# Prompt and samples as two streams through each layer of a hybrid diffusion step

## The chip, the cores and the metric

The kernel runs on one core of a Trainium2 chip. The metric is the device time of one execution in microseconds: 3137.42 us before (median of 3 runs, 3128.87 to 3143.71).

## The reference, cut to what matters

One inference step of a two-layer backbone for two groups of tokens that share all weights: 128 prompt tokens (one block of 128) and 256 latent tokens of a sample (two blocks), each 1024 wide, in float32. The groups meet in no product: the samples attend to cached keys and values, not to the prompt's.

```
def trunk_layer(x, cvec, ctx_kv, ...):
    shift1, scale1, gate1, shift2, scale2, gate2 = adaln(cvec, w_ada, b_ada)
    h = rmsnorm(x, g_attn) * (1 + scale1) + shift1
    zf, zq, zk, zv, zp = jnp.split(h @ w_in, IN_SPLITS, axis=-1)          # 1024 -> 2048
    ...                                                                     # attention, Fourier, pooling
    gf, ga, gp = jnp.split(jax.nn.sigmoid(h @ w_gate + b_gate), 3, axis=-1)
    x = x + gate1 * ((gf * branch_f + ga * branch_a + gp * branch_p) @ w_out)
    h2 = rmsnorm(x, g_ffn) * (1 + scale2) + shift2
    return x + gate2 * peer_ffn(h2, peer_wq, peer_keys, peer_u, peer_v), state

def peer_ffn(h, ...):
    q = (h @ peer_wq).reshape(B, L, 8, 2, 128)
    s = jnp.einsum('blhpc,hpnc->blhpn', q, peer_keys)                      # 16 rows of 128 key scores
    sv, si = lax.top_k(s, 16)
    ...                                                                     # best 16 of 16 x 16 sums per head
    act = jax.nn.gelu(jnp.einsum('tkd,td->tk', peer_u[ee], hh))            # 128 picked experts a token
    return jnp.einsum('tk,tkd->td', gg * act, peer_v[ee])                   # of 16384
```

## The kernel before, in words

The three blocks of 128 tokens (t = 0 the prompt, 1 and 2 the samples) go through each layer together. The weights of a layer come in 72 units of 128 x 1024: 16 for the input projection, 32 for the three gate and branch pairs (the middle passes gf, wf, gp, wp, ga, wa), 8 for the output projection, 16 for the queries. SyncE loads them in pairs of 1 MB (`pairs`, L366) into four slots of `raw`; ScalarE rounds each to a high part (`hi`, L601), GpSimd subtracts for the low part (`lo`, L504), and TensorE multiplies high by high, high by low and low by high for each block and half, 18 matmuls of 512 columns a unit (`unit`, L825). In the middle passes small steps (attention by head and block, Fourier, pooling) stand ahead of and within units, as the table `BESIDE` lays out; VectorE takes their results from two PSUM banks, which TensorE must have back before it writes the next but one.

After the queries comes the routing of all three blocks on VectorE (`top_keys`, L1329, and the loop at L1358): the best 16 of 128 key scores in 16 rows, the best 16 sums, row numbers and shares. In layer 0 TensorE computes layer 1's modulation beside it (`modulation`, L789: plain float32 matmuls whose moving tile is an unsplit 128 x 512 piece of weight). Then the samples' shares are spread into a gate matrix in DRAM (the loop at L1432).

The key loop (L1473) has 128 turns a layer. The samples' experts are dense: each turn streams one key's 128 u rows and 128 v rows (1 MB in all, high and low parts made by ScalarE and VectorE), takes 24 matmuls for u (`reduce_u`) and 12 for v (`expand_v`). The prompt's 128 picks a token are gathered: in each turn GpSimd issues two indirect DMAs, one u row and one v row for every token (L555, L558), with four buffers each, and VectorE takes a dot product with the u rows (L1489) and adds the v rows by their weight (`add_row`, L1459). All engines run programs written out by hand; each executes its instructions in order and waits on semaphores.

```
for n in range(KEYS):
    ...
    dve.wait_ge(urow_landed[n % GBUF], l * (16 * PICKS // GBUF) + 16 * (n // GBUF + 1))
    dve.scalar_tensor_tensor(PROD, UROWS[:, n % GBUF, :], 1.0, H2A, ALU.mult, ALU.mult,
                             accum_out=DOT[:, n:n + 1]).then_inc(urow_used, 1)
    dve.drain().then_inc(dot_ready, 1)
    ...
        add_row(n - 1)
```

Of the kernel before, what the change touches and what calls it, by code (L numbers as in the profile page):

```python
# [12 lines left out]
P = 128  # L13
# [52 lines left out]
C_ADA = 0  # L66
C_IN = C_ADA + 12
C_GF = C_IN + 12
C_WF = C_GF + 6
C_GP = C_WF + 6  # L70
C_WP = C_GP + 6
C_GA = C_WP + 6
C_WA = C_GA + 6
C_OUT = C_WA + 6
C_Q = C_OUT + 6
C_NEXT = C_Q + 12
C_V = C_NEXT + 12
ACCS = C_V + 6 - C_IN
FREES = ACCS - 12
assert ACCS % 6 == 0  # L80

STEPS = HEADS * TB
BESIDE = [[("z", 2), ("z", 3)], [], [("z", 4), ("z", 5), ("z", 0)], [], [("z", 1), ("z", 6), ("z", 7)], [],
          [("f", 0), ("f", 1), ("f", 2)], [], [("z", 8), ("p", 0), ("p", 1)], [], [("z", 9), ("d", 0), ("d", 1)], [],
          [("y", 0), ("y", 1)], []]
_step = 0  # L90
for _i in range(len(BESIDE), 2 * (U_WA - U_GF)):
    BESIDE.append([])
    if (_i % 2 == 0 and _i // 2 not in (8, 18)) or (_i % 2 and _i // 2 in (10, 12, 14, 16, 20, 22, 24)):
# [3 lines left out]
assert _step == STEPS + 2  # L97
X_MOD = 0
X_HT = X_MOD + 2
X_GATE = X_HT + KC  # L100
X_BES = X_GATE + 2
USE = {}
for _i in BESIDE:
    for _u in _i:
        USE[_u] = X_BES + len(USE)
X_MT = X_BES + len(USE)
X_H2 = X_MT + KC
X_QA = X_H2 + KC
X_SA = X_QA + 8
X_QB = X_SA + 6  # L110
X_SB = X_QB + 8
X_NEXT = X_SB + 6
X_IT = X_NEXT + 2
X_HA = X_IT + TB
X_G = X_HA + 2
X_U = X_G + TE // 4
AUXS = X_U - X_HT
FREED = AUXS
assert X_U % 2 == AUXS % 2 == 0

GT = 16

# [4 lines left out]
BODY = 2 * GN  # L127


def build(nc, a, o):  # L130
    with ExitStack() as ctx:
# [8 lines left out]
        Z = sb("z", [P, TB, 2 * D])  # L140
        Zf = Z[:].rearrange("p t n -> p (t n)")
        XN = Zf[:, 0:TB * D].rearrange("p (t n) -> p t n", t=TB)
        HRAW = Zf[:, TB * D:2 * TB * D].rearrange("p (k t) -> p k t", k=KC)
        M = Z[:, :, 0:D]
        GCH = Zf[:, 0:2 * TE * GN].rearrange("p (s t n) -> p s t n", s=2, n=GN)
        LTh = sb("lt_hi", [P, KC, T], F32R)
        LTl = sb("lt_lo", [P, KC, T], F32R)
        BTh = sb("bt_hi", [P, 8, T], F32R)
        BTl = sb("bt_lo", [P, 8, T], F32R)
# [3 lines left out]
        U = sb("u", [P, 13568])  # L153
# [4 lines left out]

        MODR = part(0, 2 * D, r=("p (s n) -> p s n", dict(s=2)))

# [1441 lines left out]
```

## Time and profile before

| | |
|---|---|
| median of 3 runs | 3137.42 us (3128.87 to 3143.71) |
| the profiled execution's own time | 3138.57 us |
| its span | 3136.7 us, 42521 instructions, mean granted clock 0.948 |
| TensorE, VectorE, GpSimd, ScalarE busy | 2641.8, 2326.8, 1345.0, 1220.3 us |
| moved by the DMA queues | 763.15 MB, 243 GB/s over the span |

Busy times are sums over stages with different limits, so they are read by stretch: the table of windows gives, for each stretch, how long each engine was busy, the granted clock of TensorE as a share of 2.4 GHz, the busy share of the DMA engines and what they moved. Ends of matmuls are modelled and overlap; the pace of TensorE is read from start to start. A row of the timeline gives the start, the duration and, in brackets, the idle time of that engine before it and what ended it.

### The profile page before, as it was taken

To read this page: it belongs to the slowest core of one execution; us is meant where nothing else is said; L and a number is where in the kernel's file an instruction comes from. 1 tells how busy PE (TensorE), PEld (TensorE's weight loads), DVE (VectorE), ACT (ScalarE), POOL (GpSimd) and SP (SyncE) were. 2 spreads that over 40 slices of the span, in tenths; PEclk is the share of its full clock that TensorE was granted. 3 is DMA by queue.
4 is the path that set the end of the run, shared out by engine and by line. 5 is a ranking of instruction groups with operands and counts; after the bars stand their busy time and mean duration, and the time that the engine had idled before them with its cause. 6 is when DMAs were issued, how large, how long until landed. Compare 5 with 4: busy or idle time off the path is not lost.

```text
span 3136.7 us, 42521 instructions
## 1 busy us (share of the span) xinstructions
PE 2641.8 (84%) x14476; PEld 2118.3 (68%) x14476; DVE 2326.8 (74%) x4457; ACT 1220.3 (39%) x2214; POOL 1345.0 (43%) x986
## 2 busy tenths in 40 slices
PE   7899979956899999998969989841679999998995
PEld 1476668235788878877857767631578888887785
DVE  0326545998688888888973554499868988998897
ACT  0213322136344444454432222211645544554553
POOL 0353343347444544343436334423744553443552
PEclk9999989989999999999989999875999999999998
DMA  8832232645999999999963323200589999999995
GB/s 286 268 115 88 93 121 88 229 136 164 349 356 354 351 350 345 354 348 349 349 224 130 101 88 108 105 17 0 161 303 351 361 359 342 368 359 339 349 370 206
DMA packets 241739, 763.15 MB, mean 243 GB/s; under 512 B 32145, under 2 KB 103377, under 8 KB 204369
## 3 DMA queue, kind: packets, MB, share of 16 engines
q1 hardware_dynamic: 156208, 485.56, 43.0%
q0 software_dynamic: 73728, 268.47, 22.9%
q10 hardware_dynamic: 11680, 7.78, 0.9%
q8 instruction: 42, 0.69, 0.1%
q14 instruction: 81, 0.66, 0.1%
HBM read 725.53 MB, written 39.95 MB: 244 GB/s over the span
## 4 chain that ended last, share of the span: by engine, by line
DVE 28%; issue 24%; DMA 24%; POOL 7%; DVEq 7%; PE 5%; ACT 3%; ACTq 1%; POOLq 0%; SPq 0%; PEldq 0%; PEld 0%
DMA raw<-in_experts 21%; POOL wlo L506 7%; DVE wlo L1456 6%; DVE u L1489 6%; DVEq L1491 5%; DVE u L1445 4%; ACT whi L688 3%; PE acc L838 3%; DVE z L1467 3%; DVE u L1322 2%; DVE u L1319 2%; DVE u L1478 1%; PE acc L815 1%; DMA u<-in_u_rows,rowid 1%; DVE z L1326 1%
## 5 line engine op out<-in xcount | busy, mean ns | idle before, releaser
L558 POOL DMA_INDIRECT u<-in_v_rows,rowid x256 | 444.2, 1735 | 786.2 <-DVE z L1467 748.7
L1456 DVE TENSOR_TENSOR wlo<-raw,whi 128x1024 fp32r<-128x1024 f32 x512 | 626.9, 1225 | 173.2 <-ACT whi L688 136.8
L1054 PE MATMUL aux<-lt_hi,whi 128*128 128x256 f32 x2048 | 607.8, 297 | 121.9 <-DVE wlo L1456 121.3
L688 ACT ACTIVATE whi<-raw 128x1024 fp32r<-128x1024 f32 x512 | 537.9, 1052 | 339.8 <-DMA raw<-in_experts 339.4
L1054 PE MATMUL aux<-lt_lo,whi 128*128 128x256 f32 x2048 | 585.1, 286 | 0.0
L1054 PE MATMUL aux<-lt_hi,wlo 128*128 128x256 f32 x2048 | 584.6, 285 | 0.0
L506 POOL TENSOR_TENSOR wlo<-raw,whi 128x1024 fp32r<-128x1024 f32 x144 | 356.4, 2478 | 498.9 <-ACT whi L610 498.9
L1054 PEld LDWEIGHTS aux<-lt_hi,whi 128*128 128x128 f32 x2048 | 396.9, 194 | 200.6 <-DVE wlo L1456 181.0
L1066 PE MATMUL acc<-whi,bt_hi 128*128 128x512 f32 x1024 | 414.5, 405 | 15.0 <-DVE bt_lo L1486 14.8
L1066 PE MATMUL acc<-wlo,bt_hi 128*128 128x512 f32 x1024 | 402.2, 393 | 0.0
L1066 PE MATMUL acc<-whi,bt_lo 128*128 128x512 f32 x1024 | 401.8, 392 | 0.0
L1054 PEld LDWEIGHTS aux<-lt_lo,whi 128*128 128x128 f32 x2048 | 398.2, 194 | 0.8
L1054 PEld LDWEIGHTS aux<-lt_hi,wlo 128*128 128x128 f32 x2048 | 398.0, 194 | 0.0
L555 POOL DMA_INDIRECT u<-in_u_rows,rowid x256 | 295.6, 1154 | 99.1 <-issue 77.1
L838 PE MATMUL acc<-whi,lt_hi 128*128 128x512 f32 x768 | 318.8, 415 | 17.5 <-DVEq L1159 8.4
L1467 DVE SCALAR_TENSOR_TENSOR z<-u,z 128x1024 f32<-128x1024 f32 x254 | 325.0, 1279 | 0.8 <-issue 0.8
L1489 DVE SCALAR_TENSOR_TENSOR u<-u,z 128x1024 f32<-128x1024 f32 x256 | 312.4, 1220 | 9.6 <-DMA u<-in_u_rows,rowid 9.6
L838 PE MATMUL acc<-wlo,lt_hi 128*128 128x512 f32 x768 | 306.7, 399 | 0.0
L838 PE MATMUL acc<-whi,lt_lo 128*128 128x512 f32 x768 | 306.1, 399 | 0.0
L610 ACT ACTIVATE whi<-raw 128x1024 fp32r<-128x1024 f32 x144 | 151.0, 1054 | 377.2 <-PE acc L838 276.1
L1066 PEld LDWEIGHTS acc<-whi,bt_hi 128*128 128x128 f32 x1024 | 193.5, 189 | 49.8 <-issue 14.2
L1066 PEld LDWEIGHTS acc<-whi,bt_lo 128*128 128x128 f32 x1024 | 193.5, 189 | 43.6
(169 smaller groups left out, 3753.3 us busy)
## 6 DMA issues: line engine op xcount, KB each, us to landing
raw<-in_experts SPq DMA_DIRECT2D x256, 1024.0 KB, 7.3
raw<-in_w_ada SPq DMA_DIRECT2D x96, 512.0 KB, 4.9
gmat<-u SPq DMA_DIRECT2D x32, 1024.0 KB, 5.1
z<-gmat SPq DMA_DIRECT2D x32, 1024.0 KB, 10.4
raw<-in_w_gate SPq DMA_DIRECT2D x24, 1024.0 KB, 5.2
raw<-in_w_in SPq DMA_DIRECT2D x16, 1024.0 KB, 5.5
raw<-in_peer_wq SPq DMA_DIRECT2D x16, 1024.0 KB, 5.1
u<-in_b_gate SPq DMA_DIRECT2D x6, 1536.0 KB, 7.7
```

The costliest lines, as they stand in the source:

```text
L506: pool.tensor_tensor(wlo[:, slot], raw[:, slot], whi[:, slot].bitcast(F32), ALU.subtract).then_inc(lo_ready, 1)
L555: pool.indirect_dma_start(UROWS[:, j % GBUF, :], None, a["u_rows"], row).then_inc(urow_landed[j % GBUF], 16)
L558: pool.indirect_dma_start(VROWS[:, j % GBUF, :], None, a["v_rows"], row).then_inc(vrow_landed[j % GBUF], 16)
L610: act.activation(whi[:, u % SLOTS], raw[:, u % SLOTS], ACT.Copy).then_inc(hi_ready, 1)
L688: act.activation(whi[:, i % SLOTS], raw[:, i % SLOTS], ACT.Copy).then_inc(expert_hi, 1)
L838: mm = pe.matmul(accum(use + TB * h + t)[:], x, w[:, s, h * HB:(h + 1) * HB], start=first and n == 0, stop=last and n == 2)
L1054: mm = pe.matmul(b[:, 0:TE], w[:, slot, c * P:(c + 1) * P], x[:, c, P:T], start=(c == 0 and i == 0), stop=(c == KC - 1 and i == 2))
L1066: mm = pe.matmul(accum(C_V + TB * h + t)[:], x, w[:, slot, h * HB:(h + 1) * HB], start=(first and i == 0), stop=(last and i == 2), skip_gr ...
L1456: dve.tensor_tensor(wlo[:, i % SLOTS], raw[:, i % SLOTS], whi[:, i % SLOTS].bitcast(F32), ALU.subtract)\
L1467: x = dve.scalar_tensor_tensor(SUMA, v, COEF[:, j:j + 1], SUMA, ALU.mult, ALU.add)
L1489: dve.scalar_tensor_tensor(PROD, UROWS[:, n % GBUF, :], 1.0, H2A, ALU.mult, ALU.mult, accum_out=DOT[:, n:n + 1]).then_inc(urow_used, 1)
L1491: dve.drain().then_inc(dot_ready, 1)
```

## The change

Each layer becomes two streams. The prompt's block goes through all 72 units first, by itself: its matmuls are plain float32 on the unsplit weights as they land (`prompt_unit`, two matmuls of 512 columns a unit), so this stream makes no high or low parts. Its small steps are batched over heads. Then the samples' two blocks go through the same 72 units, loaded a second time, with high and low parts as before and 12 matmuls a unit. GpSimd makes all their low parts (`lo_by_dve` is false for every unit).

VectorE does the prompt's routing at the start of the samples' pass, after the columns of their input and ahead of the bias and of every small step of the middle passes. GpSimd then gathers u rows between low parts, and 56 of the 128 dot products (`EARLY`) are taken by VectorE in the samples' pass: two behind each middle unit from the eleventh on (44), 4 more behind the columns of the merged branches, 8 behind those of the queries. The product is written over the gathered row. The key loop keeps 72 dot products (`DOT_AT`) and all 128 v rows, with 5 buffers for u and 8 for v. Input and query results are now copied out of PSUM by ScalarE. Loop, gate matrix and modulation are otherwise as before.

```diff
+DOTS = {u: 2 for u in range(U_GF + 10, U_OUT)}
+DOTS_MT, DOTS_Q = 4, 8
+EARLY = sum(DOTS.values()) + DOTS_MT + DOTS_Q
+LATE = PICKS - EARLY
+DOT_AT = {(j * KEYS) // LATE: EARLY + j for j in range(LATE)}
+assert len(DOT_AT) == LATE and all(j <= n + EARLY for n, j in DOT_AT.items())
+UBUF, VBUF = 5, 8
+AHEAD = 5
...
+_beside = [u for u in sorted(DOTS) if u < U_OUT - 1 for _ in range(DOTS[u])]
+GATHER_AT = {}
+for _j in range(UBUF, EARLY + UBUF):
+    if _j < len(_beside):
+        _u = _beside[_j] + 1
+    elif _j < len(_beside) + UBUF:
+        _u = U_OUT + 2
+    elif _j < EARLY - DOTS_Q + UBUF:
+        _u = U_OUT + 6
+    else:
+        _u = U_Q + 7
+    GATHER_AT.setdefault(_u, []).append(_j)
...
+def lo_by_dve(u):
+    return False
...
+                def prompt_pairs(u0, u1, source):
+
+                    for i, u in enumerate(range(u0, u1, 2)):
+                        if u >= SLOTS:
+                            sp.wait_ge(raw_used, l * UNITS + u - 2)
+                        elif l:
+                            sp.wait_ge(u_split, l * KEYS)
+                            sp.wait_ge(v_split, l * KEYS)
+                        else:
+                            sp.wait_ge(ada_used, 6 * KC - 2 + u)
+                        sp.dma_start(raw[:, u % SLOTS:u % SLOTS + 2, :], source(i)).then_inc(raw_landed[u // 2 % 2], 16)
...
+                def prompt_unit(u, x, use, first, last):
+
+                    pe.wait_ge(raw_landed[u // 2 % 2], l * (8 * PAIRS) + 16 * (u // 4 + 1))
+                    s = u % SLOTS
+                    for h in range(2):
+                        if first:
+                            open_acc(use + h)
+                        mm = pe.matmul(accum(use + h)[:], x, raw[:, s, h * HB:(h + 1) * HB], start=first, stop=last)
+                        if last:
+                            mm.then_inc(acc_done, 1)
+                    (pe.drain() if last else mm).then_inc(raw_used, 1)
+
                 def unit(u, lt, chunk, use, first, last, beside=None):
 
-                    pe.wait_ge(lo_ready, l * UNITS + u + 1 + SLOTS)
...
-                        for t in range(TB):
+                        for t in range(NB):
...
-
-                for t in range(TB - 1):
+                        lo(l * UNITS + i * SLOTS + s + 1, s)
+                low_parts(l, U_GF, U_GF + 10)
+                pool.wait_ge(rowid_ready, l + 1)
+                for j in range(UBUF):
+                    gather_u(l, j)
+                for u in range(U_GF + 10, UNITS):
+                    if u == U_Q + 4:
+                        root(2 * l + 1)
+                    low_parts(l, u, u + 1)
+                    for j in GATHER_AT.get(u, ()):
+                        gather_u(l, j)
+
...
+                for n in range(KEYS + AHEAD):
+                    if n < KEYS:
+                        gather_v(l, n)
+                    if n - AHEAD in DOT_AT and DOT_AT[n - AHEAD] + UBUF < PICKS:
+                        gather_u(l, DOT_AT[n - AHEAD] + UBUF)
...
+                for m in range(2):
+                    dve.wait_ge(scoresp_ready, l * 2 + m + 1)
+                    top16([(ZP[:, k * P:(k + 1) * P], SVP[:, k, :], SIP[:, k, :]) for k in range(8 * m, 8 * m + 8)])
+                    dve.drain()
+                dve.tensor_copy(SIFP.rearrange("p h q k -> p (h q) k"), SIP)
...
+                def dot(j):
+
+                    if j == 0:
+                        dve.wait_ge(h2a_ready, l + 1)
+                    dve.wait_ge(urow_landed[j % UBUF], 16 * (l * len(range(j % UBUF, PICKS, UBUF)) + j // UBUF + 1))
+                    u = UROWS[:, j % UBUF, :]
+                    dve.scalar_tensor_tensor(u, u, 1.0, H2A, ALU.mult, ALU.mult, accum_out=DOT[:, j:j + 1]).then_inc(urow_used, 1)
...
+                        for _ in range(DOTS.get(u, 0)):
+                            dot(taken)
+                            taken += 1
+                columns("ms", MRAW, lambda k, b: dve.tensor_copy(MRAW[:, k], b[:, 0:TS]))
+                for _ in range(DOTS[U_OUT - 1] + DOTS_MT):
+                    dot(taken)
+                    taken += 1
...
+                normalise(2 * l + 1)
+                columns("h2s", HRAW, modulate(1))
+                for _ in range(DOTS_Q):
+                    dot(taken)
+                    taken += 1
+                assert taken == EARLY
+                dve.drain().then_inc(dot_ready, EARLY)
...
-                    dve.wait_ge(urow_landed[n % GBUF], l * (16 * PICKS // GBUF) + 16 * (n // GBUF + 1))
-                    dve.scalar_tensor_tensor(PROD, UROWS[:, n % GBUF, :], 1.0, H2A, ALU.mult, ALU.mult,
-                                             accum_out=DOT[:, n:n + 1]).then_inc(urow_used, 1)
-                    dve.drain().then_inc(dot_ready, 1)
+                    if n in DOT_AT:
+                        dot(DOT_AT[n])
+                        dve.drain().then_inc(dot_ready, 1)
...
```

## Rows read from the trace of the kernel before

**Rows 1.** Windows: length, busy PE, PEld, DVE, ACT, POOL; clock, DMA share, GB/s.
```profile
1611.60:1635.10 23.50, 3.52 (x13) 2.15 (x12) 19.73 (x25) 7.34 (x10) 12.68 (x10) 0.55 0.38 97
1635.10:1708.00 72.90, 70.38 (x301) 57.24 (x302) 21.54 (x36) 15.79 (x15) 35.97 (x15) 0.96 0.47 151
1708.00:1922.00 214.00, 199.27 (x920) 150.07 (x918) 110.08 (x248) 63.86 (x93) 80.33 (x32) 0.98 0.32 106
1922.00:2062.00 140.00, 120.22 (x552) 97.53 (x552) 77.75 (x216) 32.48 (x41) 55.05 (x27) 0.90 0.25 90
2062.00:2180.00 118.00, 9.41 (x72) 8.05 (x72) 112.55 (x503) 13.08 (x22) 36.57 (x20) 0.57 0.00 1
2302.00:3092.00 790.00, 731.51 (x4467) 638.91 (x4468) 703.33 (x872) 391.51 (x749) 375.09 (x253) 0.99 0.94 357
...
550.00:668.00 118.00, 96.93 (x312) 26.49 (x309) 113.31 (x502) 20.01 (x34) 36.69 (x20) 0.94 0.64 215
786.00:1596.00 810.00, 739.54 (x4510) 647.27 (x4509) 705.24 (x873) 390.11 (x749) 358.62 (x256) 0.98 0.92 350
```
**Rows 2.** DMA queues (packets, MB, share) and issues (count, KB, us to landing).
```profile
q0 software_dynamic: 73728, 268.47, 22.9%
...
raw<-in_experts SPq DMA_DIRECT2D x256, 1024.0 KB, 7.3
...
raw<-in_w_gate SPq DMA_DIRECT2D x24, 1024.0 KB, 5.2
```
**Rows 3.** Timeline of TensorE: first and last matmul of one key's turn.
```profile
1597.54 0.35 PE L1054 MATMUL aux<-lt_hi,whi 128*128 128x256 f32 x1 [0.94 <-DVE wlo L1456]
...
1603.00 0.39 PE L1066 MATMUL acc<-whi,bt_lo 128*128 128x512 f32 x1
```
**Rows 4.** Chain of waits: start, us, what; one unit of 18 matmuls.
```profile
481.07 4.12 PE acc L838 x18
```
**Rows 5.** Timeline: the modulation's last eight units.
```profile
78.95 14.17 PE L815 MATMUL acc<-raw,cond 128*2 128x512 f32 x32 [0.26 <-issue]
```
**Rows 6.** Timeline of TensorE: the stop between output and query passes.
```profile
1977.65 1.54 PE L854 MATMUL aux<-ident,z 128*128 128x128 f32 x6 [11.01 <-DVEq L1310]
```
**Rows 7.** Groups by line and form: low part, dot product, gather of u rows.
```profile
L506 POOL TENSOR_TENSOR wlo<-raw,whi 128x1024 fp32r<-128x1024 f32 x144 | 356.4, 2478 | 498.9 <-ACT whi L610 498.9
...
L1489 DVE SCALAR_TENSOR_TENSOR u<-u,z 128x1024 f32<-128x1024 f32 x256 | 312.4, 1220 | 9.6 <-DMA u<-in_u_rows,rowid 9.6
...
L555 POOL DMA_INDIRECT u<-in_u_rows,rowid x256 | 295.6, 1154 | 99.1 <-issue 77.1 <-DMA gmat<-u 21.1 <-DVE u L1489 1.0
...
L1489 DVE DVE_READ_ACCUMULATOR u<-u,z 128x1 f32 x256 | 21.6, 84 | 0.0
```
**Rows 8.** Timeline of VectorE: the first step of two sets of eight key rows.
```profile
2062.26 1.65 DVE L1319 MAX8 u<-z 128x8 f32<-128x128 f32 x8
...
2072.80 1.64 DVE L1319 MAX8 u<-z 128x8 f32<-128x128 f32 x8
```
**Rows 9.** Timeline of VectorE and of GpSimd: the bias addition and one low part.
```profile
1709.36 4.42 DVE L1189 TENSOR_TENSOR u<-u,mask 128x4096 f32<-128x4096 f32 x1 [0.21 <-issue]
...
1709.69 6.31 POOL L506 TENSOR_TENSOR wlo<-raw,whi 128x1024 fp32r<-128x1024 f32 x1 [1.72 <-ACT whi L610]
```
**Rows 10.** Timeline: small steps of one attention unit.
```profile
1800.62 0.70 PE L929 MATMUL aux<-u 64*128 64x256 f32 x2
1801.57 0.42 DVE L1226 TENSOR_TENSOR u<-aux,u 128x256 f32<-128x256 f32 x1 [3.78 <-PE aux L930]
1802.61 0.50 PE L838 MATMUL acc<-whi,lt_hi 128*128 128x512 f32 x1
1804.22 0.42 DVE L1243 TENSOR_SCALAR u<-u,rsum 128x384 f32<-128x384 f32 x1
```
**Rows 11.** Timeline of TensorE: first and last of the modulation in layer 0.
```profile
560.29 14.20 PE L815 MATMUL acc<-raw,cond 128*2 128x512 f32 x32
...
649.99 1.22 PE L799 MATMUL aux<-ident,u 2*128 2x2 f32 x16
```

More of the change, by code:

```diff
@@ L96 @@
 BESIDE += [[]] * (2 * (U_OUT - U_WA))
[L97 to L119, printed above, removed]
+assert _step >= STEPS + 2
+DOTS = {u: 2 for u in range(U_GF + 10, U_OUT)}
[20 more added lines that the diff above has]
+    return False
+LO_BEFORE = {u: (sum(lo_by_dve(x) for x in range(u)), sum(not lo_by_dve(x) for x in range(u))) for u in range(UNITS + 1)}
 GT = 16
@@ L130, in build @@
+ACC_USE, ACC_FREE, AUX_USE, AUX_FREE = _bank_tables()
+assert all(AUX_USE["g", l, 0] % 2 == 0 for l in range(DEPTH))
 def build(nc, a, o):
@@ L589, in squares, with modulation @@
+            def squares(n):
+                for t in range(NB):
+                    if n:
+                        act.wait_ge(x_ready, (n - 1) * NB + t + 1)
+                    act.activation(XN[:, t], X[:, 1 + t], ACT.Square, scale=D ** -0.5, accum_out=ms[:, 1 + t:2 + t])
                     act.drain().then_inc(ms_ready, 1)
-            def modulation(n, use, p):
-                if not (isinstance(n, int) and p < 2):
+            def modulation(n, p):
+                if n or p >= 2:
                     act.wait_ge(modr_used, n * 6 + p - 1)
@@ new lines, in passed, with zp @@
+                def passed(stream, name, out):
+                    use, blocks = ACC_USE[stream, l, name], 1 if stream == "p" else NB
+                    for h in range(2):
+                        for t in range(blocks):
+                            act.wait_ge(acc_done, use + blocks * h + t + 1)
+                            x = act.activation(out(h, t), accum(use + blocks * h + t)[:], ACT.Copy).then_inc(acc_free["a"], 1)
+                    return x
+                def zp(n0):
+                    return lambda h, t: ZP[:, n0 + h * HB:n0 + (h + 1) * HB]
@@ L601, in hi @@
+                for j in range(2):
+                    queries_prompt(j)
+                for j in range(2):
+                    scores_prompt(j)
+                passed("p", "q1", zp(D))
+                act.drain().then_inc(pqp_ready, 1)
                 def hi(u):
@@ L1315, in top16 @@
+                columns("hs", HRAW, modulate(0))
                 def top16(rows):
@@ L1359, in layer, with gates @@
+                for t in range(NB):
+                    top_keys(t, 0)
+                def gates(t):
+                    dve.wait_ge(exp_ready, l * NB + t + 1)
+                    shares(SEL[:, t, 2])
+                    dve.drain().then_inc(sel_ready, 1)
+                for t in range(NB):
                     s = t % 2
```

1606 lines of the change are left out of this document (1018 added, 588 removed).

## The prediction, made before the changed kernel ran

> **What bounds the kernel now.** I read the stages first, then the pace inside the longest of them, then the pieces that the change moves. The table of stretches [rows 1] splits layer 1 into a seam (23.5 us from the last matmul of layer 0's key loop to the first unit of layer 1), the input passes (72.9), the middle passes (214), the output and query passes (140), the routing (118) and the key loop (790); between the last two lie 122 us in which the gate matrix is built, which the change leaves alone. Layer 0 has the same shape: 118 us of routing and 810 us of loop. The reader is to see that the two loops are half of the span, that the DMA queues move 350 to 357 GB/s in them and 90 to 151 GB/s in the weight passes, and that VectorE alone is busy in the routing (112.55 of 118 us).
>
> The loop is bound by bytes. One key needs 1.049 MB of experts, two gathers of 268.47 / 512 = 0.524 MB [rows 2] and 0.131 MB of gate matrix (1024 KB for 8 keys), 2.23 MB, at 357 GB/s 6.24 us; 790 / 128 is 6.17. TensorE could go faster: one key's 24 + 12 matmuls run from 1597.54 to about 1603.23 without a gap, 5.69 us [rows 3]. VectorE is busy for 703 / 128 = 5.49 us a key [rows 1].
>
> The weight passes are bound by TensorE and its small neighbours: 18 matmuls of one unit take 4.12 us [rows 4], 72 units 297 us, and the three stretches hold 427; TensorE is busy in 199 of the 214 us in the middle [rows 1].
>
> **The change part by part.** The sum is made against the profiled execution's own 3138.57 us (1.9 of it outside the span), 0.04% above the median of 3137.42, so no correction is made.
>
> *The prompt's own pass is new work on the path.* TensorE takes the prompt's pass whole, before the first unit of the samples; nothing else can fill its gaps. It has 72 units of two plain float32 matmuls. The modulation has the same moving tile in the same type, recorded as two passes per matmul: 32 records (8 units) in 14.17 us, 1.77 us a unit [rows 5]. The stationary tile there has 2 columns, here 128; I take the same price. A pair of units is one 1 MB DMA into one of two buffers, issued when the buffer's last reader is done; with little else moving, such a DMA lands after 5.2 us [rows 2]. A buffer's cycle is 5.2 + 2 x 1.77 + 0.2 = 8.94, so a pair costs 4.47 us and 36 pairs 161. The twelve small steps beside it (some 1 us of TensorE each) lengthen a buffer's use and count by half, 6. Two chains stop the pass: merge and transposition ahead of the output pass, and residual, norm and transposition ahead of the queries (the like stop before is 11 us [rows 6]); 15 together, less 4 because both buffers fill meanwhile. Prompt: 178 us a layer. Below, TensorE alone: 127 + 12 + 15 = 154. Above, landing as slow as in the loop, 7.3 [rows 2]: 199 + 17 = 216.
>
> *The samples' pass has two blocks instead of three.* A unit is 12 matmuls, 12/18 of 4.12 = 2.75 us; GpSimd's low part stays at 2.48 us [rows 7], just under it. Input: 5.7 until the first low part is there (landing, a high part, a low part), 16 x 2.75 = 44, transpositions and late slots 10: 60, so -13. Output and queries: 24 x 2.75 = 66 for 99, and the 41 us of waits that are left of the 140 stay; the gathers of rows 47 to 60 wait on GpSimd for dot products that wait for rows just gathered, one landing twice, +11 in all: 118, so -22.
>
> *The middle passes* are where the hidden work stands. VectorE goes to the prompt's routing right after the samples' columns. Price: a third of the routing's 118 us, 39, one more set of eight key rows, 10.5 [rows 8], the bias addition 4.42 [rows 9], 4 for row numbers and shares: 58. It starts about 21 us into the pass and ends at about 80 to 89; TensorE is at the third middle unit, whose transposes need banks that only VectorE frees, at 67. So some 20 us of it are not covered, and I count 20. Seven units with the Fourier and pooling steps come at 4.4 (31). In an attention unit before, TensorE spends 2.0 us on the small steps [rows 10] and VectorE 3.07 from its first add to the end of the scaling. Now VectorE has two dots of 1.22 + 0.08 [rows 7] behind that: 5.7, with semaphores 6.2, against TensorE's 2.75 + 2.0 and GpSimd's 2.48 + 2 x 1.15 [rows 7]. So VectorE sets the pace: 18 x 6.2 = 112. Two first units 6, gates and merges 14, five units with gathers 4.8 each (24): 207, of which some waits fall together; I take 200, so -14. Below, TensorE alone: 88 + 32 (16 steps of 2.0) + 14 + 20 = 154. Above, 7.1 a unit: 235.
>
> *Routing* is two blocks: layer 1 saves a third, -39. In layer 0 the modulation's matmuls run from 560.29 to 651.2 [rows 11] and were covered by VectorE's three blocks; they are late next, so only -13.
>
> *Loop.* 56 of 128 u gathers and dots leave it: 2.23 - 0.4375 x 0.524 = 2.00 MB, 5.60 us at 357 GB/s; VectorE 5.49 - 0.57 = 4.92. TensorE's 5.69 ends last, and with a small gap I take 5.85, or 749 us: -41 in layer 1 and, since layer 0 pays about 6 us of the 810 ahead of its first key, about -51. Bounds: 5.69 (another -21 each) and no gain at all. The 29 MB that leave go into stretches that move about 100 GB/s [rows 1], which hides their bytes, not GpSimd's 1.15 us each.
>
> *Seam.* The prompt's norm needs one block, and its pass no high and low parts: -8 in layer 1, -5 ahead of layer 0; between 0 and -12.
>
> **Sum.** Layer 1: -8 + 178 - 13 - 14 - 22 - 39 - 41 = +41. Layer 0: -5 + 178 - 49 - 13 - 51 = +60. 3138.6 + 101 = 3240 us, 3.2% slower. The step that decides is the first: weights are streamed twice, and the second stream isn't beside anything.
>
> **One port for two engines.** The low part that begins at 1709.69 takes 6.31 us instead of 2.40, while VectorE adds the bias for 4.42 us from 1709.36: it ends 2.2 us after the addition, about one whole low part [rows 9]. The dots are of that kind (two SBUF tiles), and before they never stand beside a low part. The Trainium skill says so as a rule (SBUF — State Buffer, "SBUF: two separate sides"): the port pair of VectorE and GpSimd is an exclusive lock, held for the whole instruction, and the other engine blocks. The row agrees; no row here shows a dot beside a low part. What it would cost is worked out from rows as rival 2: 3272 us instead of 3240.
>
> **Rivals.**
> 1. *TensorE is the only bound* (the other side). Landing hides behind the pair in use, VectorE keeps up beside the units, the loop runs gapless: 154 for 178, 154 for 200, 5.69 for 5.85. That is -24, -46 and -21 a layer, 182 in all: 3058. For: in the middle TensorE is busy for 199 us and VectorE for only 110 [rows 1]. Against: two buffers can't hide 5.2 us behind 3.5. It decides from the point where both passes of a layer together take under about 505 us (427 plus the 6, 26 and 46 that seam, routing and loop give on average); I have 556, this rival 486.
> 2. *The port is shared dearly.* A low part runs 2.4 of each 6.2 us; the first of two dots meets one in 39% and waits 1.2 on average, the scaling likewise, 0.9 a unit, 16 a layer: 3272. For: the low part of 6.31 us [rows 9]. Against: VectorE's idle time could absorb it.
> 3. *The loop gains nothing*, because the experts' two buffers and not the bytes set its pace: 3240 + 92 = 3332. For: an expert DMA takes 7.3 us to land. Against: the queues are 94% busy.
> 4. *TensorE's clock falls to 1.2 GHz in the prompt's pass*, with a gap of 2 us in every 9: 3.54 a unit, 36 x 7.08 = 255 + 17, +94 a layer: 3428. For: 0.55 granted in the seam and 0.90 in the output and query passes [rows 1]. Against: the modulation at full pace with like gaps.
>
> **How the numbers follow.** Forecast 0.38 (its own range 3185 to 3300), rival 1 0.22, rival 2 0.18, rival 3 0.12, rival 4 0.10. The range 3075 to 3370 leaves out the lower half of rival 1 and most of rival 4. A measurement of this kernel can tell about 0.5% (16 us) from no change. Faster: rival 1 and a thin tail of the forecast, less rival 1's upper end, 0.21; within 0.5%: 0.07; slower: 0.72.
>
> **What would show it.** Right: a stretch of 170 to 190 us in each layer with 1 MB DMAs and float32 matmuls in pairs 4.3 to 4.7 us apart; TensorE waiting some 20 us for VectorE at the third middle unit; middle units 6 us apart with VectorE over 80% busy; routing near 79 us in layer 1 and 105 in layer 0; keys 5.8 to 5.9 us apart. Wrong: a prompt's pass under 150 us or over 210, keys still 6.1 apart, or attention units at 4.8.

## The result, and the profile of the changed kernel

3243.59 us (median of 4 runs, 3239.94 to 3246.5) against 3138.78 (4 runs): a ratio of 1.0337, 95% interval 1.031 to 1.0365. The profiled execution took 3239.94 us, span 3238.1. The forecast was 3240, and the time is there. Its terms are not: over both layers the samples' passes came out some 88 us above theirs and the loops some 92 us below, and the two cancelled. That is what the rest of this document is about.

The table of stretches of the changed kernel, in the columns of [rows 1]. The first six are layer 1: seam, prompt's pass, the samples' input, middle, and output and query passes, routing; then the key loops of layers 1 and 0, from the first to the last turn's first matmul.

```profile
1663.80:1678.50 14.70, 1.97 (x8) 1.57 (x8) 8.90 (x16) 3.45 (x6) 2.88 (x6) 0.65 0.00 0
1678.50:1861.70 183.20, 153.72 (x412) 68.64 (x412) 31.73 (x56) 18.25 (x24) 0.74 (x2) 0.94 0.65 223
1861.70:1933.10 71.40, 55.04 (x232) 43.66 (x232) 56.60 (x230) 26.87 (x33) 43.93 (x19) 0.88 0.63 186
1933.10:2145.40 212.30, 158.12 (x657) 118.11 (x656) 173.85 (x266) 55.78 (x77) 138.49 (x73) 0.86 0.56 190
2145.40:2283.30 137.90, 87.74 (x369) 69.40 (x368) 66.75 (x154) 33.51 (x41) 82.53 (x47) 0.77 0.52 180
2283.30:2366.30 83.00, 6.18 (x49) 5.47 (x50) 79.71 (x365) 10.85 (x16) 18.59 (x10) 0.58 0.00 1
2476.50:3202.90 726.40, 715.10 (x4549) 650.92 (x4550) 644.56 (x773) 370.28 (x648) 268.46 (x195) 0.99 0.89 349
928.70:1652.60 723.90, 714.03 (x4549) 649.70 (x4550) 646.33 (x774) 370.24 (x649) 273.23 (x195) 0.99 0.89 350
```

The same stretch of layer 1's loop in the kernel before, from its first to its last turn:

```profile
2292.40:3094.20 801.80, 742.56 (x4548) 649.14 (x4549) 707.64 (x877) 395.41 (x754) 378.90 (x256) 0.99 0.93 355
```

| layer 1, us | before | forecast | measured |
|---|---|---|---|
| seam | 23.5 | 15.5 | 14.7 |
| prompt's own pass | - | 178 | 183.2 |
| samples: input passes | 72.9 | 60 | 71.4 |
| samples: middle passes | 214 | 200 | 212.3 |
| samples: output and query passes | 140 | 118 | 137.9 |
| routing | 118 | 79 | 83.0 |
| from there to the end of the span | 956.7 | 916 | 871.8 |

The sum of the measured differences is +49 (forecast +41). Layer 0 is alike, by the same boundaries: -5 ahead of it, prompt +182, the three samples' stretches together -5 (forecast -49), routing -20, the rest -99 (forecast -51): +53 (forecast +60). So the prompt's pass cost about what was said. The samples' passes, with two thirds of the weight matmuls, gave back next to nothing, and the loop gave twice its term.

Groups of instructions that answer to [rows 7] (gathers of u rows, low parts, dot products) and the DMA issues that answer to [rows 2]:

```profile
L707 POOL DMA_INDIRECT u<-in_u_rows,rowid x256 | 414.9, 1621 | 801.1 <-DVE u L1838 775.0
L701 POOL TENSOR_TENSOR wlo<-raw,whi 128x1024 fp32r<-128x1024 f32 x144 | 363.2, 2533 | 322.9 <-ACT whi L906 322.4
L1838 DVE SCALAR_TENSOR_TENSOR u<-u 128x1024 f32<-128x1024 f32 x256 | 365.5, 1445 | 22.4 <-DMA u<-in_u_rows,rowid 21.1
...
raw<-in_experts SPq DMA_DIRECT2D x256, 1024.0 KB, 6.2
raw<-in_w_gate SPq DMA_DIRECT2D x48, 1024.0 KB, 5.1
```

A dot product takes 1.445 us on average where it took 1.220: over 256 that is 58 us of VectorE spent on waiting inside the instruction. An expert's 1 MB lands in 6.2 us instead of 7.3.

Now the places, in layer 1. The prompt's pass, timeline of TensorE: 16 records are four units (two pairs).

```profile
1698.13 7.48 PE L1155 MATMUL acc<-raw,u 128*128 128x512 f32 x16 [0.91 <-DMA raw<-in_w_in]
1707.14 7.43 PE L1155 MATMUL acc<-raw,u 128*128 128x512 f32 x16 [1.53 <-DMA raw<-in_w_in]
```

Two pairs come every 9.01 us here, 4.5 a pair (forecast 4.47), each group behind a wait for a landed DMA. The clock stands at 0.94 of 2.4 GHz over the pass: rival 4 is out. Rival 3 is out too, since the loop gained.

The third middle unit: the wait of TensorE, two steps of the prompt's routing on VectorE ahead of it, and GpSimd's three low parts beside them.

```profile
1959.59 1.90 PE L1370 MATMUL aux<-ident,z 128*128 128x128 f32 x6 [19.91 <-DVE u L1850]
```
```profile
1932.72 4.33 DVE L1788 TENSOR_TENSOR u<-u,iota 128x2048 f32<-128x2048 f32 x1
1937.12 4.34 DVE L1815 TENSOR_TENSOR u<-u 128x2048 f32<-128x2048 f32 x1
```
```profile
1935.47 10.49 POOL L701 TENSOR_TENSOR wlo<-raw,whi 128x1024 fp32r<-128x1024 f32 x3 [0.57 <-ACT whi L906]
```

TensorE waits 19.91 us, as forecast (20). But the multiplication of 4.34 us (L1815) takes 2.29 the second time, when the low parts have ended, and the three low parts take 10.49 us, where three of 2.4 make 7.2: the two engines take turns, and both are late.

One attention unit and the start of the next, on ScalarE, VectorE and GpSimd:

```profile
2031.06 0.62 ACT L926 ACTIVATE u<-u,nmax 128x384 f32<-128x384 f32 x1 [6.06 <-DVE nmax L1876]
2031.68 1.04 ACT L906 ACTIVATE whi<-raw 128x1024 fp32r<-128x1024 f32 x1
```
```profile
2032.56 0.42 DVE L1889 TENSOR_SCALAR u<-u,rsum 128x384 f32<-128x384 f32 x1
2032.90 3.40 DVE L1838 SCALAR_TENSOR_TENSOR u<-u 128x1024 f32<-128x1024 f32 x1
2036.23 1.22 DVE L1838 SCALAR_TENSOR_TENSOR u<-u 128x1024 f32<-128x1024 f32 x1
...
2040.53 2.57 DVE L1889 TENSOR_SCALAR u<-u,rsum 128x384 f32<-128x384 f32 x1
```
```profile
2032.80 2.42 POOL L701 TENSOR_TENSOR wlo<-raw,whi 128x1024 fp32r<-128x1024 f32 x1 [2.16 <-ACT whi L906]
...
2040.52 2.37 POOL L701 TENSOR_TENSOR wlo<-raw,whi 128x1024 fp32r<-128x1024 f32 x1 [2.15 <-ACT whi L906]
```

The reader is to see who releases whom. ScalarE computes the unit's exponentials (2031.06), and right behind them a high part (2031.68). The exponentials release VectorE's scaling and dot products, the high part releases GpSimd's low part, so the two engines start close together. At 2032.90 a dot product starts 0.1 us after a low part and takes 3.40 us instead of 1.22; in the next unit the scaling (0.42) is the one that meets it and takes 2.57. In layer 1 one instruction of VectorE is stretched by 2.1 to 2.2 us in 15 of the 17 middle units numbered 10 to 26 (from 0), and most of these units come 7.3 to 7.7 us apart (forecast 6.2). The Trainium skill (SBUF — State Buffer, "SBUF: two separate sides") gives the rule, an exclusive lock held for the whole instruction; these rows agree, as the one low part of [rows 9] did.

### The profile page after: what moved, and what is told of

Read it like the earlier page. It is cut to its first block, busy times and chain, and to the rows that moved or that the text cites. A ratio compares the mean times of both kernels' runs of the same rounds, so it can differ in the third digit from the quotient of the medians.

```text
span 3238.1 us, 41278 instructions
## 1 busy us (share of the span) xinstructions
PE 2690.9 (83%) x14180; PEld 2093.5 (65%) x14180; DVE 2350.2 (73%) x4352; ACT 1198.4 (37%) x2018; POOL 1280.5 (40%) x966
## 4 chain that ended last, share of the span: by engine, by line
DVE 35%; issue 23%; DMA 19%; PE 10%; DVEq 5%; POOL 4%; ACT 3%; ACTq 1%; POOLq 0%; SPq 0%; PEldq 0%; PEld 0%
DMA raw<-in_experts 16%; DVE wlo L2058 8%; DVE u L1838 7%; PE acc L1172 5%; DVE u L2047 4%; DVE u L2070 3%; PE acc L1138 3%; DVEq L2095 2%; ACT whi L996 2%; POOL wlo L701 2%; POOL u L707 2%; DVE u L2082 2%; DVE u L1754 1%; DMA raw<-in_w_ada 1%; DVE u L1751 1%
## 5 line engine op out<-in xcount | busy, mean ns | idle before, releaser
L707 POOL DMA_INDIRECT u<-in_u_rows,rowid x256 | 414.9, 1621 | 801.1 <-DVE u L1838 775.0
L1506 PE MATMUL aux<-lt_hi,whi 128*128 128x256 f32 x2048 | 582.1, 284 | 15.8 <-DVE wlo L2058 13.9
L701 POOL TENSOR_TENSOR wlo<-raw,whi 128x1024 fp32r<-128x1024 f32 x144 | 363.2, 2533 | 322.9 <-ACT whi L906 322.4
L1518 PE MATMUL acc<-whi,bt_hi 128*128 128x512 f32 x1024 | 403.5, 394 | 7.1 <-DVE bt_lo L2091 7.1
L1838 DVE SCALAR_TENSOR_TENSOR u<-u 128x1024 f32<-128x1024 f32 x256 | 365.5, 1445 | 22.4 <-DMA u<-in_u_rows,rowid 21.1
L715 POOL DMA_INDIRECT u<-in_v_rows,rowid x256 | 288.7, 1128 | 121.7 <-issue 76.3
L2070 DVE SCALAR_TENSOR_TENSOR u<-u,coef 128x1024 f32<-128x1024 f32 x254 | 324.8, 1279 | 0.3 <-issue 0.3
L1155 PE MATMUL acc<-raw,u 128*128 128x512 f32 x576 | 279.8, 631 | 45.2 <-DMA raw<-in_w_gate 14.9
L1172 PE MATMUL acc<-whi,lt_hi 128*128 128x512 f32 x512 | 232.6, 454 | 70.1 <-POOL wlo L701 51.4
L1155 PEld LDWEIGHTS acc<-raw,u 128*128 128x128 f32 x576 | 108.8, 199 | 187.8 <-issue 132.6
```

The source lines that it names most:

```text
L701: pool.tensor_tensor(wlo[:, slot], raw[:, slot], whi[:, slot].bitcast(F32), ALU.subtract).then_inc(lo_pool, 1)
L707: pool.indirect_dma_start(UROWS[:, j % UBUF, :], None, a["u_rows"], bass.IndirectOffsetOnAxis(ap=ROWID[:, j:j + 1], axis=0))\
L715: pool.indirect_dma_start(VROWS[:, j % VBUF, :], None, a["v_rows"], bass.IndirectOffsetOnAxis(ap=ROWID[:, j:j + 1], axis=0))\
L1155: mm = pe.matmul(accum(use + h)[:], x, raw[:, s, h * HB:(h + 1) * HB], start=first, stop=last)
L1172: mm = pe.matmul(accum(use + NB * h + t)[:], x, w[:, s, h * HB:(h + 1) * HB], start=first and n == 0, stop=last and n == 2)
L1506: mm = pe.matmul(b[:, 0:TS], w[:, slot, c * P:(c + 1) * P], x[:, c, :], start=(c == 0 and i == 0), stop=(c == KC - 1 and i == 2))
```

## The experiments

Where no interval is given, the time is of a single execution and set beside 3239.94; it is read by stretches, each against the same stretch of the changed kernel. The kernel before, timed beside the first four experiments, took 3126.53 us and beside the next five 3140.40, so a dozen us in a single time say little. The prompt's pass of layer 1, from its first matmul to the samples' first, took 188.5 to 195.0 us in five runs that leave it alone (190.2 in the changed kernel). The middle passes are taken here from the first unit of the first gate to the first unit of the output pass, which is 230.8 us in the changed kernel's layer 1 (the merge behind the last unit is in it) and 220.1 in the kernel before.

### The port: low parts behind the dot products

```
+                    if U_GF + 12 <= u < U_OUT:
+                        pool.wait_ge(urow_used, l * PICKS + sum(DOTS.get(x, 0) for x in range(u - 1)))
                     low_parts(l, u, u + 1)
                     for j in GATHER_AT.get(u, ()):
                         gather_u(l, j)
```

> The changed kernel, but in the middle passes GpSimd begins the low part of a unit only when VectorE has taken the two dot products of the unit two before it; nothing is left out. Theory A (one port for two engines: low part and dot products are released by the same ScalarE work and meet in each attention unit, and one waits about 2.1 us for the other): the dot products fall from 1.45 us on average to 1.25, the attention units from 7.5 us apart to 5.8 to 6.2, the middle passes of a layer from 212 us to 185 to 192, the time from 3239 to about 3190. Theory B (VectorE's own work and the semaphores between the engines set the 7.5 us): units stay at 7.3 to 7.7 and the time within 10 us of 3239, or above it because low parts now come later.

3388.48 us, 149 slower; the middle passes grew to 300 us, with most attention units 9 to 13 us apart. VectorE and GpSimd around one unit:

```profile
2161.64 1.23 DVE L1840 SCALAR_TENSOR_TENSOR u<-u 128x1024 f32<-128x1024 f32 x1 [8.82 <-DMA u<-in_u_rows,rowid]
```
```profile
2164.21 2.35 POOL L701 TENSOR_TENSOR wlo<-raw,whi 128x1024 fp32r<-128x1024 f32 x1 [6.63 <-DVE u L1840]
2166.71 0.95 POOL L707 DMA_INDIRECT u<-in_u_rows,rowid  x1 [0.15 <-issue]
```

Theory A missed the time; theory B allowed for one above 3239, but not for units this far apart. The dot products do fall to 1.24 us on average, but the gathers now stand in GpSimd's queue behind a low part that waits for dot products, and each pair of dot products waits for rows that were issued too late (8.82 us here). A wait put into a queue holds all that is behind it. The edit was mended:

```
-        _u = _beside[_j] + 1
+        _u = _beside[_j]
...
+                    if u < U_OUT:
+                        for j in GATHER_AT.get(u, ()):
+                            gather_u(l, j)
+                        if u >= U_GF + 12:
+                            pool.wait_ge(urow_used, l * PICKS + sum(DOTS.get(x, 0) for x in range(u - 1)))
                     low_parts(l, u, u + 1)
...
```

> The changed kernel, but in the middle passes GpSimd issues the gathers for a unit's two dot products one unit earlier and ahead of the low part, and begins the low part only when VectorE has taken the dot products of the unit two before it. In the first experiment the gathers stood behind that wait, so that each pair of dot products waited for rows to land; here they do not. Theory A (one port for two engines): two dot products take 2.45 us in every attention unit, the units come 5.8 to 6.2 us apart instead of 7.5, the middle passes fall from 231 and 232 us (first unit of the first gate to first unit of the output pass) to 200 to 208, the time from 3239 to about 3190. Theory B (VectorE's own work and semaphores): units stay above 7.2 us, the time within 10 us of 3239. Theory C (rows land too late whatever the order): VectorE waits for landed rows, and the time is above 3239.

3197.92 us, 42 faster; middle passes 205.8 us. Its stretch, and one unit on VectorE and GpSimd:

```profile
1912.80:2118.60 205.80, 152.71 (x665) 113.88 (x665) 164.69 (x284) 57.91 (x77) 142.17 (x78) 0.88 0.60 207
```
```profile
1999.59 1.26 DVE L1844 SCALAR_TENSOR_TENSOR u<-u 128x1024 f32<-128x1024 f32 x1
...
2000.78 1.21 DVE L1844 SCALAR_TENSOR_TENSOR u<-u 128x1024 f32<-128x1024 f32 x1
```
```profile
1997.04 2.40 POOL L701 TENSOR_TENSOR wlo<-raw,whi 128x1024 fp32r<-128x1024 f32 x1
...
2002.83 2.40 POOL L701 TENSOR_TENSOR wlo<-raw,whi 128x1024 fp32r<-128x1024 f32 x1
```

The low part (1997.04 to 1999.44) ends before the dot products start, and the next begins after them. Nothing was taken away: same instructions, same bytes, in another order on GpSimd. The attention units mostly come 5.4 to 5.8 us apart. Theory A holds: the meeting on the port cost 25 us in layer 1's middle passes, 21 of them in the units 10 to 24. Behind these, the last units grew by 8 us, and the merge ahead of the output pass fell by 12.

### The early dot products undone

```
-DOTS = {u: 2 for u in range(U_GF + 10, U_OUT)}
-DOTS_MT, DOTS_Q = 4, 8
+DOTS = {}
+DOTS_MT, DOTS_Q = 0, 8
...
```

> The changed kernel with 8 early dot products a layer (those behind the query columns) instead of 56; the other 120 stand in the key loop with their gathers. Two streams, prompt's pass and routing are as changed. Theory A (VectorE sets the pace of the attention units, so each dot product taken there is on the path): attention units fall from 7.5 us to 4.8 to 5.4, the middle passes from 231 to 185 to 195, output and query passes by about 8; the loop goes back to 6.2 to 6.4 us a key, 65 to 90 us longer; the time ends between 3270 and 3330. Theory B (dot products in the middle are hidden in idle time of VectorE): middle passes within 8 us of 231, the time 3370 or more.

3211.13 us, 29 faster than with 56 early ones. Middle passes and key loop of layer 1, and the first weight matmul of two attention units in a row:

```profile
1921.40:2102.60 181.20, 144.41 (x664) 108.48 (x664) 109.17 (x199) 57.80 (x78) 89.91 (x39) 0.91 0.37 128
...
2398.10:3173.80 775.70, 733.77 (x4549) 646.68 (x4549) 699.02 (x864) 387.65 (x740) 341.22 (x243) 0.99 0.92 359
```
```profile
2013.80 0.50 PE L1172 MATMUL acc<-whi,lt_hi 128*128 128x512 f32 x1
...
2019.17 0.50 PE L1172 MATMUL acc<-whi,lt_hi 128*128 128x512 f32 x1
```

The mechanism is A's, but A's time (3270 to 3330) had the wrong sign: it expected 65 to 90 us back in the loop, and 49 came. The 44 dot products of the middle cost (230.8 - 181.2) / 44 = 1.13 us each, output and query passes fall from 119.0 to 102.5 besides, and in the loop each of the 48 brought (775.7 - 726.4) / 48 = 1.03 us. Moving them as the change did was a loss in itself. With the port freed, the price in the middle is (205.8 - 181.2) / 44 = 0.56, and the kernel with early dot products (3197.92) is 13 us faster than this one (11 by middle, output and query passes and loops): with GpSimd's order changed, the loss becomes a small gain. The attention units come 5.4 us apart here, with no pause of TensorE above 0.35 us in one: they are at TensorE's own pace. Two dot products between the low parts add 0.4 us to that; half of the 24.6 us (12) stands in units 27 to 30, of which the last three have no small steps.

### The loop: bytes or VectorE

The first kernel gathers 56 u rows a layer once more in the loop, into a buffer that nothing reads; the second has VectorE take 56 dot products of a resident row:

```
...
+                    if n < KEYS and n not in DOT_AT:
+                        if extra:
+                            pool.wait_ge(extra_landed, 16 * (l * EARLY + extra))
+                        j = extra
+                        pool.indirect_dma_start(XTMP2f, None, a["u_rows"],
+                                                bass.IndirectOffsetOnAxis(ap=ROWID[:, j:j + 1], axis=0))\
+                            .then_inc(extra_landed, 16)
...
```
```
+                    else:
+                        dve.scalar_tensor_tensor(XTMP2f, H2A, 1.0, H2A, ALU.mult, ALU.mult, accum_out=JUNK[:, n:n + 1])
+                        dve.drain()
```

> The changed kernel, but in the key loop GpSimd also gathers the 56 u rows of the early dot products once more, into a buffer that nothing reads before the loop has ended; no dot product is added. It puts 29 MB a layer back and nothing on VectorE. Theory A (bytes set the pace of the loop before, and taking 0.23 MB a key away left TensorE as the bound): keys go from 5.62 us apart back to 6.2 to 6.3, first to last key from 724 and 726 us to about 790 to 800, the time from 3239 to about 3380. Theory B (VectorE's dot products set it): keys stay at 5.62 to 5.7, the time within 20 us of 3239.

> The changed kernel, but in the 56 turns of the key loop that have no dot product VectorE takes one of the prompt's rows with itself, on data that is there already, into a place that nothing reads; no byte is added. It puts 56 x 1.3 = 73 us of VectorE back in each loop. Theory A (bytes): keys stay at 5.62 us, the time within 15 us of 3239. Theory B (VectorE's dot products were what held the loop before): keys go to 6.1 or more, the time to 3350 or more.

3338.37 and 3317.93 us. The loop of layer 1, first with the bytes, then with VectorE's work:

```profile
2530.20:3303.50 773.30, 733.64 (x4548) 654.24 (x4549) 645.78 (x772) 365.75 (x647) 337.69 (x251) 0.98 0.93 366
```
```profile
2522.80:3275.70 752.90, 731.04 (x4548) 650.36 (x4549) 704.24 (x878) 371.57 (x646) 270.30 (x195) 0.98 0.86 336
```

Neither theory alone: of the 75.4 us between 801.8 and 726.4 the bytes bring 46.9 back and VectorE's work 26.5. (In the first run GpSimd also waits 23.2 us, in four places, for one extra gather to land before it issues the next, so it is not bytes alone.) Together (the kernel above, with 48 of the 56) they bring 49.3, hardly more than the bytes: the two losses overlap. VectorE, at 704 of 753 us, is late for a turn now and then by itself. Nor was the pace before an even one: half of its turns came at most 5.78 us apart, and the mean of 6.31 is raised by the slowest quarter, 6.9 us and more. The 26 us between 775.7 and 801.8 (eight more early rows, five and eight row buffers for four) were not taken apart.

### The prompt's pass: one unit a DMA

```
-                    for i, u in enumerate(range(u0, u1, 2)):
+                    for i, u in enumerate(range(u0, u1)):
...
-                        sp.dma_start(raw[:, u % SLOTS:u % SLOTS + 2, :], source(i)).then_inc(raw_landed[u // 2 % 2], 16)
+                        sp.dma_start(raw[:, u % SLOTS, :], source(i // 2)[:, i % 2, :]).then_inc(raw_landed[u % SLOTS], 16)
...
```

> The changed kernel, but the prompt's own pass loads its weights as 72 DMAs of one unit (512 KB) into four buffers instead of 36 of two units into two; same bytes, nothing left out. Theory A (two buffers cannot hide the landing: 1.5 to 1.9 us of TensorE waiting in each pair): the waits at pairs go, the prompt's pass falls from 183 us to 158 to 165 a layer, the time from 3239 to about 3195. Theory B (the pass is set by TensorE, by its small steps and by the two chains at merge and norm): the pass stays within 5 us of 183 and the time within 12 us of 3239.

3221.1 us, and the pass in layer 1:

```profile
1672.40:1838.30 165.90, 149.98 (x412) 69.04 (x412) 31.73 (x56) 18.25 (x25) 0.74 (x2) 0.94 0.75 246
```

Theory A for the pass: 165.9 us (162.8 in layer 0, from 182.4). The waits were those of the trace above, 0.9 to 1.9 us once in two pairs (the expectation has them in each pair). Of these 37 us the time shows 19; other stretches of this run are longer (4.5 us in layer 0's loop, 3 and 2 in the middle passes), and why stays open.

### The tables of the samples' attention

SyncE issues seven DMAs with cached keys, bias tables, gate bias and cached values between the first pairs of the samples' weights. Its queue in the changed kernel:

```profile
1862.69 3.45 SPq L591 DMA_DIRECT2D u<-toeplitz  x4
1866.19 3.58 SPq L595 DMA_DIRECT2D u<-in_b_gate  x1
...
1871.01 6.94 SPq L553 DMA_DIRECT2D raw<-in_w_in  x2
```

The next weights are issued 8.6 us late and land late behind 3.5 MB of tables: TensorE waits 6.1 us for the fifth input unit. The experiment issues the tables between the prompt's query weights instead:

```
+                prompt_pairs(U_Q, U_Q + 4, weights(a["peer_wq"], 0))
+                sp.wait_ge(out_done_p, l + 1)
+                ...                                       # the seven DMAs, unchanged
+                prompt_pairs(U_Q + 4, U_Q + 8, weights(a["peer_wq"], 0, 2))
```

> The changed kernel, but the seven DMAs with the samples' cached keys, cached values, bias tables and gate bias (4 MB a layer) are issued between the prompt's query weights instead of behind the first two pairs of the samples' input weights. Theory A (VectorE's chain of columns, prompt's routing and mask addition decides when the middle passes go on): the input passes fall from 72 us to 60 to 64, but the wait of 20 us at the third middle unit grows by as much less 0 to 4 us; the time falls by no more than 8 us. Theory B (the input passes are on the path by themselves): the time falls by 16 to 24 us.

3251.85 us. Input and middle passes of layer 1:

```profile
1870.80:1936.80 66.00, 53.51 (x234) 42.22 (x233) 56.18 (x228) 25.36 (x30) 43.51 (x18) 0.92 0.44 147
1936.80:2169.90 233.10, 158.63 (x665) 118.25 (x665) 190.65 (x284) 58.97 (x81) 153.65 (x81) 0.83 0.57 196
```

The input passes fall by 5.8, the middle ones grow by 2.3, and the prompt's pass, beside which the tables now move, by 6.4: nothing is gained, and the time is out of both forecasts. The third middle unit came 1.6 us later, a little less than theory A said, so theory A is not shown by this run. Nor does this run show what the tables cost beside the prompt's weights: 6.4 us lie just outside what that pass varies by, and in layer 0 it grew by 0.7. The next run shows it better.

### All together

Five edits, the last two of which are not above: the mask addition and the prompt's shares go behind the fifth middle unit's steps, and 52 dot products are early (`DOTS_MT, DOTS_Q = 3, 5`), so that the gathers behind merge and queries need not wait for one another.

> The changed kernel with five edits together: unit loads in the prompt's pass (e2_single_units), gathers first and low parts behind the dot products (e5_gathers_first), tables early (e7_tables_early), mask addition and shares of the prompt's routing moved from before the small steps to behind the fifth middle unit's, and 52 early dot products instead of 56, so that none behind the merge or the queries waits for a row gathered there, with the gathers that wait for dot products placed behind low parts. If the losses found so far are separate they add: prompt's pass -19 a layer, attention units -25, mask -5, output and query passes -9, loop +5: about -106 in all, 3133, level with the kernel before. If VectorE's chain through the samples' pass only hands the wait on, the time ends above 3175.

3137.03 us. The sum came as expected, its terms only in part. The prompt's pass fell by 10 and 14 us for 19, and it is 8 and 6 us longer than with the same unit loads and the tables left where they were: the tables cost that much there. The mask addition only moved its wait on (the third middle unit comes 4 us earlier, the fifth takes 12.6 us instead of 6.4). Output and query passes gave 15 for 9, and the input passes 5 and 8, which the sum did not have. What is left shows between output and query passes, where TensorE waits 22.9 us; VectorE (two of its five dot products) and GpSimd there:

```profile
2095.37 3.22 DVE L1837 SCALAR_TENSOR_TENSOR u<-u 128x1024 f32<-128x1024 f32 x1
...
2098.53 3.42 DVE L1837 SCALAR_TENSOR_TENSOR u<-u 128x1024 f32<-128x1024 f32 x1
```
```profile
2094.82 12.60 POOL L702 TENSOR_TENSOR wlo<-raw,whi 128x1024 fp32r<-128x1024 f32 x4 [0.60 <-ACT whi L913]
```

Five dot products behind the merge take 14.2 us, each but the last behind a whole low part, and the residual waits behind them. So three of them go behind the residual, the gathers behind GpSimd's roots, the tables to the first gate's weights (where TensorE waits anyway), and the last third of the prompt's routing is cut in pieces behind the small steps of middle units:

```
+                PIECES = {1: [(equal, 0)], 2: [(times, 0), (total, 0)], 3: [(equal, 1)], 4: [(times, 1)], 5: [(total, 1), (rows,)],
+                          6: [(masked, 0), (masked, 1)], 7: [(masked, 2), (masked, 3), (prompt_shares,)], 9: [(masked, 4)], 11: [(masked, 5)],
+                          13: [(masked, 6)], 15: [(masked, 7)]}
...
+                    for f, *x in PIECES.get(i, ()):
+                        f(*x)
```

> The changed kernel with what the runs so far point to: unit loads in the prompt's pass, gathers first and low parts behind the dot products (up to the second unit of the output pass), 52 early dot products of which three stand between the residual and the norm, gathers that wait for dot products behind GpSimd's roots, the tables loaded among the first gate's weights, and the last third of the prompt's routing (one-hot products, row numbers) and the mask addition cut in pieces behind the small steps of the middle units. Against e8_all (3135): prompt's pass 163 to 166 instead of 169 to 174 (-6 a layer), the wait at the third middle unit and the one at the fifth (20 and 12 us) together 14 us instead of 32 (-10 to -18), the stop between output and query passes 20 us instead of 29 (-8): 3080 to 3095 by the theory that VectorE's chain and the port decide. If the pieces only move the wait along the middle passes, 3115 to 3125.

3100.55 us, between the two theories: the long third and fifth units are gone, but the middle passes fell by 7 to 8 us only, since later units took over a part of the wait. The same kernel, timed several times:

> The same kernel as e9_best, timed in rounds against the kernel before: 3090 to 3110 against 3130 to 3143, a ratio of 0.985 to 0.992, if its one look was typical; if that look was a lucky one, level with the kernel before.

3101.84 us (median of 4, 3090.5 to 3108.16) against 3130.34: 0.9907, interval 0.9872 to 0.9942: 0.9% under the kernel before, a small gain but clear of the interval, and some 4% under the changed kernel, which was not timed beside it. Its layer 1, prompt's pass, then middle, output and query passes, and the loop:

```profile
1609.30:1773.20 163.90, 147.15 (x412) 68.05 (x412) 31.73 (x56) 18.28 (x25) 0.74 (x2) 0.96 0.76 249
...
1839.90:2038.40 198.50, 154.91 (x665) 114.85 (x665) 167.11 (x299) 59.63 (x81) 141.50 (x76) 0.90 0.68 229
2038.40:2141.90 103.50, 82.78 (x360) 66.46 (x360) 70.79 (x131) 31.73 (x40) 68.53 (x39) 0.85 0.50 179
2334.30:3060.90 726.60, 713.19 (x4548) 648.82 (x4549) 653.53 (x782) 381.38 (x657) 279.42 (x199) 0.99 0.89 352
```

And this kernel with 8 early dot products instead of 52:

```
-DOTS = {u: 2 for u in range(U_GF + 10, U_OUT)}
+DOTS = {}
...
```

> The same kernel as e9_best with 8 early dot products a layer (behind the residual and the query columns) instead of 52: the 44 of the middle passes stand in the key loop. With the low parts out of their way, a dot product in the middle costs about 0.6 us (206 against 180 us of middle passes in e5_gathers_first and e6_no_early, over 44), and one in the loop 1.2 us (793 against 737 us over 48). Theory A (the port and not the dot products made early dot products a loss): middle passes 201 to about 177, loop 741 to about 792, the time 3140 to 3160. Theory B (early dot products don't pay even so): the time 3100 or less.

3135.08 us: middle passes 176.4, loop 776.7. The middle passes came as theory A said (177) and the loop grew by 50 (51 said); the time ended 5 us below its range because output and query passes fell as well (93.3 us for 103.5). Theory B is out. With the low parts out of their way early dot products pay, 33 us of the time here (44 of them, one run against a median of four); as the change placed them they lost 29 (48 of them).

## Why the forecast's time was right and its steps were not

- *Prompt's own pass, +178*: +183 and +182. The working held where no small steps stand (4.5 us a pair), and unit loads showed what the landing cost: with four loads under way 17 and 20 us a layer go. A unit's matmuls took 1.86 us for 1.77.
- *Samples' input passes, 60*: 71.4. The step that failed is 5.7 until the first low part and 2.75 a unit from then on: I did not look at what SyncE issues between the weights. Without these tables the passes took 66.0, so they are half of the miss. The other 6 us were not taken apart; TensorE does half of the prompt's key scores between these units, which has no line in the term.
- *Middle passes, 200*: 212.3. The wait of 20 us at the third unit was right (19.91). "5.7, with semaphores 6.2" was not: 7.5. That is rival 2, and its price was wrong by more than half: I took the start of a low part as random against the dot products (0.9 us a unit), and it is tied to them, since ScalarE releases both one right after the other. What is lost is 2.1 to 2.2 us in nearly every unit, most of one low part (2.4). With the port freed the attention units mostly come 5.4 to 5.8 us apart, so VectorE's price is the 5.7 without any allowance for semaphores; without dot products they come 5.4 apart, for the forecast's 2.75 + 2.0 of TensorE. (The upper bound of 235 does not follow from 7.1 for 18 units, which gives 223; it has the five units with gathers at 7.1 as well.)
- *Output and query passes, 118*: 137.9. The gathers that wait for dot products on GpSimd hold up the low parts, as said, but by more than 11. The wait of TensorE for the low part behind six such gathers:

```profile
2183.07 1.69 POOL L707 DMA_INDIRECT u<-in_u_rows,rowid  x1 [3.48 <-DVE u L1838]
...
2192.54 6.98 POOL L701 TENSOR_TENSOR wlo<-raw,whi 128x1024 fp32r<-128x1024 f32 x3
```
```profile
2195.03 0.76 PE L1172 MATMUL acc<-whi,lt_hi 128*128 128x512 f32 x1 [7.67 <-POOL wlo L701]
```

TensorE waits 7.67 us there and 10.54 at a second such place, in the query pass. The run with 8 early dot products keeps the second wait (10.34) and loses the first, and with it the stop between the two passes shortens by 7 us: 102.5 for 119.0 to the end of the queries.
- *Routing, -39 and -13*: -35 and -20.
- *Loop, -41 and -51*: -85 and -99 by the same boundaries. (By its own figures the second term was 810 - 6 - 749, -55 and not -51.) Rival 1's loop is what came: after the first turns the keys come 5.62 us apart without a gap, 726.4 / 127 = 5.72 on average for my 5.85, 17 us in layer 1. And the pace before was read too low: 790 / 128 = 6.17 divides a window that does not hold all 128 turns; from first to last turn it is 801.8 / 127 = 6.31, 18 us. The other 9 lie ahead of the first turn and behind the last (112.4 and 42.5 us before, 110.2 and 35.2 after). The cause was half the truth: the bytes weigh most, but VectorE's work alone also held the loop.
- *What decides*: "weights are streamed twice, and the second stream isn't beside anything" stands: 183 us a layer are new, and 35 + 85 + 9 come back. That the sum was met is luck: the samples' passes came out 44 us a layer above their terms and the loop 44 to 48 below its own.

## What to carry to other kernels

Before work is put into another engine's idle time, look at what releases it and what releases its neighbour on a shared port: two instructions freed by the same work met here in 15 of 17 units, and a busy share tells nothing of it. Order can then be worth more than place: early dot products lost 29 us beside the low parts and gained some 13 once GpSimd's order kept the two apart, and 33 in the best kernel. Measure a loop's pace from the first start of a turn to the last, not by a window divided by the count.

## What was not expected of the hardware

Not only VectorE loses on the port. GpSimd's three low parts beside the one-hot products took 10.49 us for 7.2, while back-to-back low parts kept VectorE waiting most of one each time (3.2 to 3.4 us for dot products of 1.22).

And waits cost twice, because the granted clock of TensorE fell after them. In the changed kernel, right behind the wait of 19.91 us, it was 0.50 (1.2 GHz) for 3.4 us, with matmuls 0.43 us apart, and then 1.00 (2.4 GHz), with matmuls 0.23 us apart:

```profile
1961.70:1965.10 3.40, 3.40 (x9) 2.64 (x8) 0.24 (x1) 0.00 (x0) 0.00 (x0) 0.50 0.00 0
1965.40:1969.80 4.40, 4.10 (x22) 3.23 (x21) 1.24 (x3) 1.06 (x1) 2.39 (x1) 1.00 0.02 4
```

Over the samples' middle passes it was 0.86 where it had been 0.98 [rows 1], over output and query passes 0.77 for 0.90. So the 657 matmul records of the middle passes kept TensorE busy for 158 us, where 199 x 657 / 920 = 142 would be expected.
